# Hybrid decoder layer on eight cores: vectors spread by TensorE, split closings, reordered loads and reordered ScalarE and GpSimd work

**Trace summary.** The page is one execution under the profiler, slowest core; times in us unless marked ns, Lnnn a source line. Parts: engine busy times, 40 slices in busy tenths (PEclk is TensorE's granted clock), DMA queues, the critical chain, the costliest instruction groups (busy, mean ns, idle before and its releaser), DMA issues.

```text
span 937.4 us, 15236 instructions; the slowest of 8 cores (926.7 to 937.4 us)
## 1 busy us (share of the span) xinstructions
PE 798.6 (85%) x5145; PEld 437.9 (47%) x5145; DVE 421.0 (45%) x861; ACT 337.2 (36%) x588; POOL 242.1 (26%) x349
## 2 busy tenths in 40 slices
PE   0228889988899978799698999899989998999895
PEld 0113344544444434456344654465446544654772
DVE  4214365656665655334145335433453254316415
ACT  2125467787777777424101420142013201310110
POOL 2322257566576655441000000000000000000000
PEclk9998899999999989799989999999999999999998
DMA  9999997931249981449913001300130013001101
GB/s 155 154 209 183 150 169 142 167 103 49 84 106 182 209 154 53 101 125 191 165 47 135 23 1 45 135 24 2 45 134 24 1 45 134 2 1 68 69 1 45
DMA packets 49549, 89.90 MB, mean 96 GB/s; under 512 B 10033, under 2 KB 30225, under 8 KB 49442
## 3 DMA queue, kind: packets, MB, share of 16 engines
q0 software_dynamic: 34144, 37.49, 29.1%
q1 hardware_dynamic: 15330, 51.45, 16.7%
HBM read 108.07 MB, written 20.32 MB: 137 GB/s over the span
## 4 chain that ended last, share of the span: by engine, by line
PE 54%; DMA 16%; DVE 12%; issue 6%; POOL 4%; ACT 3%; SPq 2%; another core or an unknown queue 1%; DVEq 0%; POOLq 0%; ACTq 0%
PE ps L907 17%; PE ps L888 11%; PE ps L892 11%; DMA W<-w_in 5%; DMA W<-w_down 5%; PE ps L849 4%; PE ps L704 3%; DVE st L1191 2%; DMA RX<-xp 2%; PE ps L678 2%; DVE ps L1358 1%; DVE RX L1362 1%; PE ps L753 1%; PE ps L754 1%
## 5 line engine op out<-in xcount | busy, mean ns | idle before, releaser
L1176 ACT ACTIVATE sg<-ps 128x384 f32<-128x384 f32 (+1 forms) x132 | 61.6, 470 | 346.4 <-PE ps L888 346.3
L907 PE MATMUL ps<-W,RH 128*128 128x512 bf16 x748 | 164.4, 382 | 11.1 <-DMA W<-w_down 11.1
L1375 DVE TENSOR_TENSOR RH<-sg,ps 128x384 bf16<-128x384 f32 (+1 forms) x132 | 69.5, 531 | 176.8 <-PE ps L892 141.4
L704 PE MATMUL ps<-W,RH 128*128 128x512 bf16 (+1 forms) x552 | 122.1, 373 | 20.7 <-DMA W<-w_in 12.8
L907 PEld LDWEIGHTS ps<-W,RH 128*128 128x128 bf16 x748 | 73.4, 98 | 100.4 <-issue 14.3
L888 PE MATMUL ps<-RH,WA 128*128 128x384 bf16 (+1 forms) x528 | 95.7, 326 | 18.5 <-DVE RH L1375 18.5
L892 PE MATMUL ps<-RH,WA 128*128 128x384 bf16 (+1 forms) x528 | 96.0, 327 | 0.0
L888 PE MATMUL ps<-RH,RX 128*128 128x384 bf16 (+1 forms) x528 | 91.9, 317 | 0.0
L892 PE MATMUL ps<-RH,RX 128*128 128x384 bf16 (+1 forms) x528 | 91.9, 317 | 0.0
L704 PEld LDWEIGHTS ps<-W,RH 128*128 128x128 bf16 x552 | 53.7, 102 | 74.3 <-issue 33.7
L520 POOL TENSOR_SCALAR rsP<-mvP 128x1 f32<-128x1 f32 x17 | 3.8, 221 | 320.3 <-DVE mvP L1193 320.3
(11 more groups left out here) (155 smaller groups left out, 970.0 us busy)
## 6 DMA issues: line engine op xcount, KB each, us to landing
RX<-w_ada POOLq DMA_DIRECT2D x12, 1024.0 KB, 27.8
RR<-x1d SPq DMA_DIRECT2D x24, 512.0 KB, 3.6
x1d<-RX SPq DMA_DIRECT2D x17, 512.0 KB, 4.2
yp<-RR SPq DMA_DIRECT2D x16, 512.0 KB, 2.7
RX<-xp SPq DMA_DIRECT2D x12, 512.0 KB, 8.2
xa<-x1d SPq DMA_DIRECT2D x10, 512.0 KB, 5.4
WA<-w_gate POOLq DMA_DIRECT2D x1, 2816.0 KB, 26.5
WA<-w_up POOLq DMA_DIRECT2D x1, 2816.0 KB, 33.9
```

The source lines that it names most:

```text
L704: ins = e.matmul(out=out[:, 0:w], lhsT=hT[:, k, :], rhs=w_in_sb[:, k, c0:c0 + w], start=(k == 0), stop=(k == 7))
L907: ins = e.matmul(out=bank(b + half), lhsT=hidT[:, f, t * 128:(t + 1) * 128], rhs=wd_sb[:, f, half * 512:(half + 1) * 512], start=(f == 0), ...
L1176: e.activation(out=sg[:, (f % 2) * 384:(f % 2) * 384 + N], in_=bank(2 * (f % 2))[:, 0:N], func=AF.Silu).then_inc(s_si, 1)
L1375: e.tensor_tensor(out=hidT[:, f, 0:N], in0=sg[:, (f % 2) * 384:(f % 2) * 384 + N], in1=bank(2 * (f % 2) + 1)[:, 0:N], op=ALU.mult).then_in ...
```

**Starting point.**

| what | value |
|---|---|
| time, median of 3 | 934.84 us |
| the profiled execution's own time | 938.91 us |
| span of its slowest core | 937.4 us |
| TensorE busy, matmuls | 798.6 us (85%) |
| VectorE, ScalarE, GpSimd busy | 421.0, 337.2, 242.1 us |
| chain that ended last | TensorE 54%, DMA 16%, VectorE 12%, issue 6% |
| mean DMA share, 0 to 24, 24 to 71, 71 to 106, 106 to 145 us | 0.98, 1.05, 1.12, 1.15 |
| DMA share 370 to 410, 410 to 420, 420 to 460 us | 0.30, 0.85, 1.10 |
| last matmul starts its last block of 88 at / VectorE closes the last tile from / the last VectorE operation starts, and takes | 906.89 / 926.16 / 933.01, 1.28 us |
| TensorE's waits for VectorE's rotated q and k, 14 times | 20.1 us |

**Task.**

```python
# D = 1024, D_FF = 2816; prompt (4, 4096, D), samples (128, 8, D), one layer
def _modulate(x, shift, scale):
    return _layer_norm(x) * (1 + scale) + shift
def _post(x, f, gate, g, b):
    return _layer_norm(ALPHA * x + gate * f, g, b)

mp = silu(c) @ w_ada + b_ada              # six parts of D: shift, scale, gate, twice
z = _modulate(y, mp[0], mp[1]) @ w_in     # q (512) | k (128) | v (128) | zu (512) | zv (512)
q, k = rotary(q), rotary(k)
u, gv = gelu(zu), layer_norm(gelu(zv), sgu_g, sgu_b)
att = attention(q, k, v, window=128, sinks)
sgu = u * (tril(w_s) @ gv + b_s)          # in chunks of 128, 8 heads
y = _post(y, concat([att, sgu]) @ w_o, mp[2], ln1_g, ln1_b)
h = _modulate(y, mp[3], mp[4])
y = _post(y, (silu(h @ w_gate) * (h @ w_up)) @ w_down, mp[5], ln2_g, ln2_b)
```

**Modification.** Seven edits and two reorderings.

1. The vectors (gain and bias of the gated values, ln1's gain and bias, the gate's bias) come as four single rows by DMA; TensorE spreads each over 128 partitions through `vsel`, and ScalarE copies it. Four transfers of 128 x 1024 f32 go. x of tile 3 is loaded after the second part of w_in instead of the first.
2. w_o is loaded ahead of ada blocks 4 and 5; the samples' gating weights are loaded and masked later; ada blocks 4 and 5 are computed at tile 3 instead of tile 2, into other banks, and blocks 6 to 9 later.
3. The scores: the four products of keys and queries first, then the four mask matmuls, instead of product and mask in turn.
4. The mixer's closing goes by halves of 512 columns, each as soon as its half of the w_o product is there.
5. w_down comes in two parts instead of three, the first (14 of 22 row blocks) already at the mixer's last step; piece 1 of w_up is loaded earlier too.
6. In the FFN the next group's first two tiles are loaded before the last tile's store; the closing of a group's last tile is spread over the steps 0, 1 and 2 of the next group.
7. The very last tile's down matmuls and closing go by halves, with two stores.
8. ScalarE's norm of the closed tile (`norm_close`) stands behind gelu and the copy of q and k; GpSimd's terms for the gated values (`terms_gv`) stand ahead of ln1's gain, and ln1's bias behind the gated values.

```diff
-ADA_IN = {2: (4, 5), 3: (6,), 4: (7,), 5: (8,), 6: (9,), 12: (10,), 13: (11,)}
+ADA_IN = {4: (6,), 5: (7,), 6: (8,), 10: (9,), 12: (10,), 13: (11,)}
+GATE_IN = 3
-        WD = [(0, 5), (5, 14), (14, NF)]
+        WD = [(0, 14), (14, NF)]
@@ sync_program
+            e.dma_start(out=vrow[0:3, :], in_=vecs[0:3, :]).then_inc(d_row, 16)
+            e.dma_start(out=vrow[3:4, :], in_=b_gate[0:1, :]).then_inc(d_row, 16)
             load_x(1)
...
             e.wait_ge(d_win[0], 16)
             load_x(2)
-            e.dma_start(out=sgu_gb, in_=vecs[0:1, :].broadcast_to([128, D])).then_inc(d_sgu, 16)
+            e.wait_ge(d_win[1], 16)
             load_x(3)
-            e.dma_start(out=gate1[:], in_=b_gate[0:1, :].broadcast_to([128, D])).then_inc(d_bg1, 16)
-            for i in range(2):
-                e.dma_start(out=lnv[:, i, :], in_=vecs[1 + i:2 + i, :].broadcast_to([128, D])).then_inc(d_ln, 16)
...
             for g, qs in enumerate(GROUPS):
+                nxt = GROUPS[g + 1] if g + 1 < NG else []
+                for q in nxt[0:2]:
+                    if q != 3:
+                        load_xa(q)
                 if g:
                     store_y(qs[0] - 1)
                     load_res(qs[1])
-                nxt = GROUPS[g + 1] if g + 1 < NG else []
-                for q in nxt:
-                    if q != 3:
-                        load_xa(q)
+                for q in nxt[2:]:
+                    load_xa(q)
@@ pool_program
             terms_x(0)
...
+            e.dma_start(out=w_o_sb, in_=w_o.rearrange("(k p) n -> p k n", p=128)).then_inc(d_wo, 16)
             terms_x(1)
             load_ada(4)
             load_ada(5)
-            e.dma_start(out=w_o_sb, in_=w_o.rearrange("(k p) n -> p k n", p=128)).then_inc(d_wo, 16)
...
+                if p == NPOS + 1:
+                    e.wait_ge(s_txr, NQ)
+                    load_piece(wub, w_up, 1, d_wub)
                 if mixed(a):
                     terms_close(a)
-                    x1_gain(a)
                 if p < NPOS:
                     terms_gv(p)
                 if mixed(a):
-                    x1_bias(a)
+                    x1_gain(a)
                 if p < NPOS:
                     gate_values(p)
+                if mixed(a):
+                    x1_bias(a)
...
-            load_piece(wub, w_up, 1, d_wub)
             load_piece(wgb, w_gate, 2, d_wgb)
             load_piece(wub, w_up, 2, d_wub)
-            e.wait_ge(s_wo, NQ)
-            for n in (1, 2):
-                load_down(*WD[n], d_wd[n])
+            e.wait_ge(s_wo, 2 * NQ)
+            load_down(*WD[1], d_wd[1])
@@ pe_program, scores (prompt tiles)
                 for kvh in range(2):
                     r = slice(kvh * 64, (kvh + 1) * 64)
...
+                    for n in range(2):
+                        e.matmul(out=bank(1 + 2 * kvh + n), lhsT=qkT[r, (t - 1 + n) % 2, 512:640], rhs=qkT[r, t % 2, 0:512],
+                                 start=True, stop=False)
+                for kvh in range(2):
+                    mask(bank(1 + 2 * kvh), 0 if t == 1 else 1)
+                    mask(bank(2 + 2 * kvh), 2).then_inc(s_sc, 1)
@@ pe_program, new
+            def spread(v):
...
+                for half in range(2):
+                    ins = e.matmul(out=bank(2 + half), lhsT=vsel[:, v, :], rhs=vrow[:, half * 512:(half + 1) * 512],
+                                   start=True, stop=True)
+                ins.then_inc(s_vm, 1)
@@ pe_program, down
+                if q == NQ - 1:
+                    for half in range(2):
+                        for f in range(NF):
+                            ins = e.matmul(out=bank(b + half), lhsT=hidT[:, f, t * 128:(t + 1) * 128],
+                                           rhs=wd_sb[:, f, half * 512:(half + 1) * 512], start=(f == 0), stop=(f == NF - 1))
+                        ins.then_inc(s_dn, 1)
+                    return
@@ pe_program, tile loop
+                if p == GATE_IN:
+                    e.wait_ge(s_ex, 2 * (p - 1))
+                    ada_gate(4, p)
+                    ada_gate(5, p)
+                    e.wait_ge(s_ada, ADA_NO[5])
@@ act_program, tile loop
                     table(AF.Gelu_apprx_tanh, 0)
-                if mixed(p - 2):
-                    norm_close(p - 2)
                 if early:
                     gelu_v(p)
                     copy_qk_t(p)
+                if mixed(p - 2):
+                    norm_close(p - 2)
@@ act_program, new
+            def copy_vector(v):
+                e.wait_ge(s_vm, v + 1)
+                e.copy(out=(sgu_gb, lnv[:, 0, :], lnv[:, 1, :], gate1[:])[v], in_=bank(2, 2)).then_inc(s_vec, 1)
@@ dve_program, close_mixer
+                for half in range(2):
+                    c = slice(half * 512, (half + 1) * 512)
+                    f_ = bank(6 + half)
+                    e.wait_ge(s_wo, 2 * p - 1 + half)
...
+                    own.done(e.tensor_tensor(out=f_, in0=f_, in1=(gate_s if p == SMP else gate1)[:, c], op=ALU.mult))
...
+                    ins = e.scalar_tensor_tensor(out=xt[:, c], in0=xb(p)[:, c], scalar=ALPHA, in1=f_, op0=ALU.mult, op1=ALU.add)
...
+                    own.done(e.bn_stats(out=st[:, half * 6:(half + 1) * 6], in_=xt[:, c]))
@@ dve_program, FFN
                     if g and f == 0:
-                        close_norm(qs[0] - 1)
+                        close_stats2(qs[0] - 1)
+                    if g and f == 1:
+                        close_centre(qs[0] - 1)
+                    if g and f == 2:
+                        close_scale(qs[0] - 1)
...
-            close(NQ - 1)
-            close_norm(NQ - 1)
+            close_last(NQ - 1)
```

More of the change, by code:

```diff
@@ L254, in build_nc @@
         invb = WA.take(8)
+        trl = WA.take(256, BF16).rearrange("p (g t) -> p g t", g=2)
+        vrow = WA.take(D)[0:4, :]
+        vsel = WA.take(512)[0:4, :].rearrange("p (v n) -> p v n", v=4)
         RX = Region("RX", 45056)
@@ L333, in build_nc @@
         d_wub = [sem("d_wub%d" % n) for n in range(3)]
-        d_wd = [sem("d_wd%d" % n) for n in range(3)]
+        d_wd = [sem("d_wd%d" % n) for n in range(2)]
         s_act, s_dve, s_pool = sem("s_act"), sem("s_dve"), sem("s_pool")
@@ L490, in sync_program @@
                         load_res(q + 2)
-            store_y(NQ - 1)
+            for half in range(2):
+                c = slice(half * 512, (half + 1) * 512)
+                e.wait_ge(s_y, NQ + half)
+                e.dma_start(out=y_dst(NQ - 1)[:, c], in_=res[(NQ - 1) % 2][:, c]).then_inc(d_y[(NQ - 1) % 2], 16)
             e.wait_ge(d_osgv, 16)
@@ L670, in ada_gate @@
                 e.wait_ge(d_ring[c % NSLOT], 16 * (c // NSLOT + 1))
[L671 to L676, removed]
+                e.wait_ge(s_sTe, 1)
+                for n, grp in enumerate((1, 0)):
+                    if c // 2 == 5:
+                        e.wait_ge(s_ada, ADA_NO[c - 1] - (c % 2 if n == 0 else 0))
+                        if n:
+                            e.wait_ge(s_gl, p)
                     for k in range(8):
-                        ins = e.matmul(out=bank(b), lhsT=siluTe[:, grp, k, :], rhs=wa[:, k, :], start=(k == 0), stop=(k == 7))
+                        ins = e.matmul(out=bank(gate_banks(c)[n]), lhsT=siluTe[:, grp, k, :], rhs=wa[:, k, :],
+                                       start=(k == 0), stop=(k == 7))
                     ins.then_inc(s_adamm, 1)
@@ L750, in transpose_cache, with mask @@
                 ins.then_inc(s_kTcp, 1)
-            def masked_scores(b, keys, queries, mk):
-                e.matmul(out=b, lhsT=keys, rhs=queries, start=True, stop=False)
+            def mask(b, mk):
                 return e.matmul(out=b, lhsT=ident[:], rhs=mask_sb[:, mk, :].unsqueeze(1).broadcast_to([128, 4, 128]),
@@ L764, in scores @@
                 t = tile_of(p)
+                if p == SMP:
+                    e.wait_ge(s_kTc, 2)
+                    for kvh in range(2):
+                        r = slice(kvh * 64, (kvh + 1) * 64)
+                        e.matmul(out=bank(1 + 2 * kvh), lhsT=qkTs[r, 512:640], rhs=qkTs[r, 0:512], start=True, stop=False)
+                        for s in range(16):
+                            e.matmul(out=bank(2 + 2 * kvh)[:, s * 32:(s + 1) * 32], lhsT=kTc[r, s, :], rhs=qTs[r, s, :],
+                                     start=True, stop=True)
+                    for kvh in range(2):
+                        mask(bank(1 + 2 * kvh), 3).then_inc(s_sc, 1)
+                    return
                 for kvh in range(2):
                     r = slice(kvh * 64, (kvh + 1) * 64)
[L767 to L778, removed]
+                    for n in range(2):
+                        e.matmul(out=bank(1 + 2 * kvh + n), lhsT=qkT[r, (t - 1 + n) % 2, 512:640], rhs=qkT[r, t % 2, 0:512],
+                                 start=True, stop=False)
+                for kvh in range(2):
+                    mask(bank(1 + 2 * kvh), 0 if t == 1 else 1)
+                    mask(bank(2 + 2 * kvh), 2).then_inc(s_sc, 1)
```

(72 more changed lines are left out.)

73 lines of the change are left out of this document (47 added, 26 removed).

**Forecast.** The prediction took TensorE to set the pace, with a separate hole in each stage. Gains of 8 + 13 + 12 + 22 + 3 = 58 us gave 877 us, raised to 881 for overlap with other waits, range 864 to 902.

**Outcome.** New time over old: 0.9746, so faster.

The changed kernel takes 911.56 us (median of 4 runs, 908.57 to 915.28), beside 935.28 us for the kernel before on the same chip: ratio 0.9746, interval 0.9703 to 0.9789. That is 24 us faster. Forecast were 881 us, with 864 to 902.

A forecast was written before the change was run, and what follows sets the result against it.

The forecast's parts named there:

- Turns: Between FFN groups: TensorE's 18.5 us wait for the gated product, and half-clock matmuls after it, mostly go; 16 + 6 = 22 us.
- Start: Kernel start: four transfers fewer save 11 us of DMA before w_in lands; replacement matmuls and copies add a little; 8 us.
- Mixer tiles: Mixer: grouped masks, halved closing, later norm and earlier gating terms save 0.8 us a tile, over 16 tiles 13 us.
- the score block: Mixer, TensorE: eight score matmuls take 0.32 us each instead of 0.22; grouping the masks saves 0.6 us a tile.
- The two reorderings: Mixer, ScalarE and GpSimd: earlier gelu and gating terms shorten the way; the later bias holds the tile near 16.2 us.
- Handover: Mixer to FFN: loading 14 of 22 w_down blocks earlier removes an 11.1 us wait; 11 us plus 1 us of low clock.
- End: Closing behind the last matmul: about half a tile's work goes, 3 us.
- The strongest rival: Mixer: new orders delay the next norm some 2 us a tile, early ada blocks wait; 50 us lost, about 940; slower 0.03.

**Why the prediction was wrong.**

The time fell by 24 us where 54 were forecast. The cause of the 24 us is the turn between the FFN's groups: with the earlier loads of the next tiles and the spread closing put alone into the kernel before, it took 915.3 us beside 939.1 (ratio 0.9743), as much as the whole change (0.9746). The rest of the change cancels: on the slowest cores the start gained 5.3 us, the passage from mixer to FFN 3.8 and the end 2.6, and the mixer between them lost 12.8. The cause of the missing 30 us is mostly in the mixer: with the two reorderings of ScalarE and GpSimd undone the kernel took 897.5 us beside 939.1 (ratio 0.9532), so they cost 2.2% or some 20 us. That the mixer would gain 13 us is the step of the prediction that failed: from tile 2's to tile 17's w_o product (w_o is the projection that ends each tile of the mixer) it lost 12.8 us on the slowest cores, 266.1 us before and 278.9 after.

- **Turns, forecast 22 us: right.** The argument was that, between two groups of the FFN, VectorE sits in the closing of the last tile or waits for the next tile's load, while TensorE waits 18.5 us for the gated product and then runs at half clock. The groups went from 90.3 to 94.5 us down to 87.03 us each, the granted clock from 499 to 818 us is 1.00, and the stretch to the fifth group's downs is 22.5 us shorter. The last group gave some 3.6 us more, so 26 us in all. Of one turn's 4.2 us of waits in the kernel before, 3.3 stand behind the load, which was issued only after the last tile's store, and 0.9 behind the closing; the two parts of the edit were not tried apart.
- **Start, forecast 8 us: near in size, by another way, so by luck.** The argument was that four transfers of 0.52 MB less let w_in, the weights of the mixer's projection, land sooner, and that what replaces them adds a little work. The second part of w_in (2048 KB) did land sooner, 39.8 us after its issue instead of 47.5. But the sixteen matmuls that spread the vectors took 13.3 us of TensorE, and the projection behind the first scores starts at 81.98 us instead of 81.86 on the profiled cores (81.5 instead of 84.7 in the mean of eight). What was gained came later: w_o, now loaded ahead of the gate's blocks, no longer keeps TensorE waiting (4.4 us), and tile 1's w_o product, which ran at a low granted clock (0.57 from 107 to 113 us) behind that wait, takes 3.6 us instead of 6.1. It starts at 94.6 us instead of 107.0, but 7 us of that are the two gate blocks, which now come after it; at tile 2's product, with these blocks done in both kernels, the changed one is 5.3 us ahead (7.8 in the mean).
- **Mixer tiles, forecast 13 us of gain: the step that failed.** The forecast was 0.8 us less for each of 16 tiles, from a shorter block of score matmuls, a closing by halves, and the two reorderings. The forecast for the score block itself was 0.6 us. It became shorter by more than that: it takes 1.4 us (170.45 to 171.87) where it took 2.5 (176.64 to 179.11). The step from there to a shorter tile was wrong: TensorE was not what held the tile. It had 1.4 us of idle time in a tile of 17 before and has 2.7 after, and with the reorderings undone, the scores grouped and the closing halved, tile 2 to tile 17 takes 265.0 us where the kernel before takes 266.1 (262.6 and 264.5 in the mean of eight cores). The halved closing alone makes no difference that could be measured (911.0 us with it in one piece).
- **The two reorderings, forecast as part of that gain: the wrong sign.** The prediction saw that gelu would start sooner and the gating terms come sooner, and it saw that the bias would stand just before the next x's terms and hold the tile near 16.2 us. It did not see that the gain had been running in a wait. Before, GpSimd did ln1's gain (2.35 us) while the statistics of the gated values were still on their way: wholly so in tiles 15 and 16, up to the last 0.9 us in a steady tile. After, it waits 3.7 us in a steady tile and over 10 us in tiles 15 and 16, and does the terms of the gated values, the gain, the gated values and the bias one behind the other before the terms of the next x, on which the next tile's norm waits. In a steady tile that loop is 17.0 us long, no longer than the tile before, and takes away what the shorter scores could have given. The loss itself is in single tiles: the w_o products of tiles 8 and 9 stand 23.3 us apart instead of 19.7, those of 10 and 11 22.0 instead of 19.1, those of 13 and 14 18.3 instead of 15.5, and those of tiles 14 to 17, where the FFN's first tiles hang on the same terms, stand 22.6, 22.5 and 19.4 us apart instead of 23.0, 19.0 and 17.0. With nothing changed but the terms of the next x put ahead of the bias, 13 us came back (901.6 us, ratio 0.9607). GpSimd's order undone alone (911.0 us, ratio 0.9722) or ScalarE's alone (914.9 us, ratio 0.9769) gave back little or nothing, since each order is enough to push the gain out of its wait.
- **Handover, forecast 12 us: a net of 4.** The forecast for the passage from the mixer to the FFN was that an earlier load of w_down ends TensorE's wait for it. The wait of 11.1 us for w_down is gone, and the first group's downs take 28.7 instead of 41.8 us. But the stretch ahead of them is 9.3 us longer. There VectorE waits 9.5 us for the next tile's load. Its row after, and the one of before:

```profile
434.90 1.29 DVE L1259 BATCH_NORM_STATS2 st<-RR 128x6 f32<-128x512 f32 x2 [9.50 <-DMA RR<-x1d]
```

```profile
420.10 1.28 DVE L1191 BATCH_NORM_STATS2 st<-RR 128x6 f32<-128x512 f32 x2 [1.55 <-DMA RR<-x1d]
```

  The load was issued at 417.3 us, 17 us behind tile 17's w_o product (18 before), and the four loads of this kind took a median of 18.0 us to land instead of 11.0. With 14 of w_down's 22 row blocks now loaded from 388 us on, the DMA share is 1.08 from 399 to 417 us and 1.02 from 417 to 435, where it was 0.11 from 392 to 410 and 0.85 from 410 to 420. TensorE waits 7.4 us for the load's product, and part of the rest is low clock after that wait (0.81 from 435 to 455 us; before, 1.00 throughout). With the reorderings undone this wait is still 5.5 us and the stretch still 67.4 us instead of 60.6, so most of it belongs to the changed loads. The loads' order was not tried by itself; this part is read from the traces.
- **End, forecast 3 us: right.** The forecast was that about half a tile's work goes from the closing behind the last matmul. The last matmul ends at about 903.7 us and the span at 912.5, 8.8 us behind it; before it was 926.0 and 937.4, 11.4 us.

The strongest rival that the prediction named was this order of GpSimd and ScalarE costing 2 us a tile. That was close to what happened in kind (0.9 us a tile on average, from 266.1 to 278.9 us over 15 tiles), but it stood in the prediction as the rival, and the sum took the gain.

**What to carry to other kernels.**

Before an order is changed so that something urgent comes first, look at what the engine does in the wait ahead of the urgent work: filler that is moved behind it can land on the path (here 2.35 us of filler a tile, and 20 us in all), and one engine's order is enough to lose it, even where the other's is kept. A shorter block on TensorE shortens a stage only if the chain shows that stage to be held by TensorE; here 1.1 us of scores less became 1.3 us of wait more. Small loads put ahead of a store in an in-order queue, and a closing cut into pieces between urgent products, were together worth as much as all eight items (0.9743 against 0.9746). Work that replaces a transfer has a price of its own on its engine: four transfers less cost 13.3 us of matmuls, and little was left of the gain at that place.

**What the runs showed of the hardware.**

- Products of 64 contracted rows that lie in the two halves of the array overlap. Four of them, two for each half, start 0.54 us before the mask matmuls that follow (170.45 and 170.99), so 0.14 us each, where one of 512 columns takes 0.22. In turn with the mask matmuls, as in the kernel before, all eight took 0.32 us each. The Trainium skill, page "TensorE: Matmul & The Clock Gate", section "Part 3: Packing small matmuls — row/col tiling", says that several matmuls which each use a part of the array can run in it concurrently; this trace agrees, with 0.14 against 0.22 us.

```profile
170.45 0.61 PE L801 MATMUL ps<-RH 64*128 64x512 bf16 x4
...
170.99 1.04 PE L774 MATMUL ps<-RR,ident 128*128 128x512 bf16 x4
```

- GpSimd's operation on one column (L537) takes 1.31 us when it starts just behind VectorE's centring (580.57 to 581.85 us), which reads two tensors from SBUF, and 0.22 us one tile later, where VectorE centres only from 591.44 on. Its mean for the FFN's closings rose from 221 to 861 ns: before, the centring came behind it. The Trainium skill, page "GPSIMD Engine Reference", section "8. Key points", says that GpSimd shares its SBUF interfaces with VectorE and that VectorE instructions with two SBUF inputs contend; the trace agrees with 1.31 against 0.22 us. VectorE then waits 0.97 us for the scale, but TensorE does not wait in those groups.

```profile
580.63 1.31 POOL L537 TENSOR_SCALAR rsP<-mvP 128x1 f32<-128x1 f32 x1 [7.47 <-DVE mvP L1261]
...
590.59 0.22 POOL L537 TENSOR_SCALAR rsP<-mvP 128x1 f32<-128x1 f32 x1 [7.94 <-DVE mvP L1261]
```
